# The first expert pass gets its token columns by one-hot products instead of a gather, and the router's choice for three of the four token blocks moves into the output projection

### What does this kernel compute?

```python
for l in range(DEPTH):                                    # DEPTH = 2
    mod = (cond @ w_ada[l] + b_ada[l])[:, None, :]
    sh1, sc1, g1, sh2, sc2, g2 = jnp.split(mod, N_MOD, axis=-1)
    h = rms_norm(x, norm1[l]) * (1.0 + sc1) + sh1
    x = x + g1 * hybrid_mixer(h, ...)                     # attention; ends in merged @ w_o
    h = rms_norm(x, norm2[l]) * (1.0 + sc2) + sh2
    x = x + g2 * grouped_moe(h, w_router, router_bias, w1[l], w3[l], w2[l])

def grouped_moe(h, w_router, router_bias, w1, w3, w2):    # 16 experts in 4 groups, width 512
    scores = jax.nn.sigmoid(h @ w_router)
    biased = scores + router_bias
    # the best group by the sum of its two best experts, then the best 2 experts of that group
    ...
    # each expert block gathers its tokens, runs
    #   (silu(xb @ w1[e]) * (xb @ w3[e])) @ w2[e]
    # and its rows, weighted, are added back to their tokens
```

### What does the change do?

- The normed rows of the second half are stored by chunk, so that a chunk of 128 columns is contiguous. Four matmuls per chunk, of the normed rows against a one-hot matrix of "token stands at place n of pass 0", leave pass 0's columns already turned in two PSUM banks; ScalarE scales them into `xsT`. The gather of pass 0, its eight transposes and its table of 16 small matmuls are gone.
- Sigmoid, choice, ranks and one-hots are done in two parts: blocks 0 to 2 during groups 6 and 7 of the output projection, block 3 behind it. Twenty-four of the 32 one-hot matmuls need only the first part.
- The table for the other ten passes (16 small matmuls) moves from ahead of pass 0 to the third chunk of its second half of up products.
- Layer 1's shift and scale rows, 32 matmuls of one column in layer 0, become four row sums behind pass 0's up products and reach `mod_c` through HBM. The products that nobody reads, in layer 1, are gone.
- The load of `w3` of the third expert no longer waits for the gather of pass 0; that of its `w1` waits for the one-hot products.

```diff
@@ order of the expert weight loads (SyncE)
                 wait(sp, xn_st, l * 64 + 64)
+                wait(sp, xo_r, l * 2 + 2)
                 load_w1(2, rank[2])
-                wait(sp, xg_s[0], l * (16 * gathers(0)) + 16)
                 wait(sp, lp4_r, l * NT + NT)
...
-                wait(pool, ft_s, l + 1)
                 wait(pool, x1, l * 8 + 8)
-                gather(0)
+                if l < DEPTH - 1:
+                    pool.dma_start(next_rows[0:P:32, :], b_ada_v[l + 1, 0]).then_inc(nb_s, 16)
                 wait(pool, tb_s, l * 2 + 1)
                 for p in range(1, 3):
                     gather(p)
+                if l < DEPTH - 1:
+                    wait(pool, nr_s, l + 1)
+                    pool.dma_start(mod_v[l + 1, 0], next_rows[0:P:32, :]).then_inc(nst_s, 16)
+                    wait(pool, nst_s, l * 16 + 16)
+                    pool.dma_start(mod_c[:, :, :], mod_d[l + 1, 0:2 * D].rearrange("(m c p) -> p m c", m=2, c=NC),
+                                   allow_slow_non_contiguous=True).then_inc(nc_ld, 16)
...
@@ ScalarE
+                    if t == NT - 2:
+                        if l:
+                            act.wait_ge(wx_s, 2 * l)
+                        A(warm_x[:, 0:1], ones[:, 0:1], ACT.Sigmoid).then_inc(wx_s, 1)
+                        scores(0, 0, NT - 1)
+                        A(warm_x[:, 1:2], ones[:, 0:1], ACT.Sqrt).then_inc(wx_s, 1)
...
-                tokens_out(l * TR + TR_X0, 0, 0)
+                for c in range(NC):
+                    if c % 4 == 0:
+                        act.wait_ge(xo_r, l * 2 + c // 4 + 1)
+                    A(xsT[:, 0, c, :], hot_bank(c)[:, c % 4 * P:(c % 4 + 1) * P], ACT.Identity,
+                      scale=scale2(c), bias=shift2(c)).then_inc(xa_s, 1)
...
@@ VectorE
+                dst = xn[:, t, :] if base % 2 == 0 else by_chunk(xn[:, t, :])
+                return TS(dst, x[:, t, :], rstd[:, t:t + 1], None, ALU.mult).then_inc(xn_s, 1)
...
+                def first_tokens(part, t0, t1):
+
+                    at, n = STATIC[0], t1 - t0
+                    v.wait_ge(rk_r, l * 2 + part + 1)
+                    TS(first_rank[:, t0:t1, 0], rank[:, t0:t1, at], 1.0, None, ALU.add)
+                    TS(first_rank[:, t0:t1, 1], rank[:, t0:t1, at + 1], float(FIRST_ROWS + 1), None, ALU.add)
+                    v.drain()
+                    STT(first_rank[:, t0:t1, 0], first_rank[:, t0:t1, 0], float(FIRST_ROWS), first_rank[:, t0:t1, 0], ALU.is_le, ALU.mult)
+                    v.drain()
+                    TT(first_oh[:, :, t0:t1, :], oh12.rearrange("p k (t e) -> p k t e", e=E)[:, :, t0:t1, at:at + 2],
+                       first_rank[:, t0:t1, :].unsqueeze(1).broadcast_to([P, 2, n, 2]), ALU.mult)
+                    v.drain()
+                    v.tensor_reduce(first_row[:, :, t0:t1], first_oh[:, :, t0:t1, :], X, ALU.add)
+                    v.drain()
+                    TT(first_tok[:, t0:t1], first_row[:, 0, t0:t1], first_row[:, 1, t0:t1], ALU.add)
+                    v.drain()
+                    for t in range(t0, t1):
+                        ins = TS(first_hot[:, t, :], iota_b, 1.0, first_tok[:, t:t + 1], ALU.add, ALU.is_equal)
+                    ins.then_inc(hs_s, 1)
...
-                    if n == 0 and t >= 2:
-                        finish_logits(t - 2)
+                    if k == 4:
+                        finish_logits(0)
+                    if k == 3:
+                        copy_partial(0)
+                    if k == 5:
+                        copy_partial(1)
+                    if k == 6:
+                        first_tokens(0, 0, NT - 1)
...
+                    if k == 5:
+                        copy_partial(2)
+                        v.wait_ge(lg_r, l * NT + 3)
+                        finish_logits(1)
+                        finish_logits(2).then_inc(lg_s, 1)
+                        choose(0, 0, NT - 1)
+                finish_logits(NT - 1).then_inc(lg_s, 1)
+                choose(1, NT - 1, NT)
+                first_tokens(1, NT - 1, NT)
...
@@ TensorE
+                        if k == 6 and c == 1:
+                            logits(1)
+                            x_transposes(2)
+                        if k == 6 and c == 4:
+                            partial_logits(2)
+                        if k == 6 and c == 6:
+                            logits(2)
+                        if k == 7 and c == 5:
+                            ranks(0, NT - 1)
...
+                def first_tokens(c, t0, t1):
+
+                    for t in range(t0, t1):
+                        ins = pe.matmul(hot_bank(c)[:, c % 4 * P:(c % 4 + 1) * P], xn[:, t, c * P:(c + 1) * P],
+                                        first_hot[:, t, :], start=False, stop=t == NT - 1 and c % 4 == 3)
+                    return ins
+
+                pe.wait_ge(hs_s, l * 2 + 1)
+                pe.wait_ge(xn_s, l * 2 * NT + NT + NT - 1)
+                pe.wait_ge(x1, l * 8 + 6)
+                for c in (0, 4):
+                    pe.matmul(hot_bank(c)[:, :], ones_b, utri_b[:, 0:1].broadcast_to([P, 512]), start=True, stop=False)
+                first_tokens(0, 0, NT - 1)
                 x_transposes(NT - 1)
+                for c in range(1, 3):
+                    first_tokens(c, 0, NT - 1)
                 partial_logits(NT - 1)
+                first_tokens(3, 0, NT - 1)
                 logits(NT - 1)
+                for c in range(4, NC):
+                    first_tokens(c, 0, NT - 1)
+                ranks(NT - 1, NT)
+                pe.wait_ge(hs_s, l * 2 + 2)
+                pe.wait_ge(xn_s, l * 2 * NT + NT + NT)
+                for c in range(NC):
+                    ins = first_tokens(c, NT - 1, NT)
+                    if c % 4 == 3:
+                        ins.then_inc(xo_r, 1)
...
+                def next_rows_sums():
+
+                    pe.wait_ge(nu_s, l * NX + NX)
+                    for q in range(4):
+                        ins = pe.matmul(bank[7][32 * q:32 * q + 1, :], ones[:, 0:1], nx_acc[:, q * 512:(q + 1) * 512], start=True, stop=True)
+                    ins.then_inc(nm_r, 1)
...
-                pe.wait_ge(xg_s[0], l * (16 * gathers(0)) + 16)
-                token_transposes(l * TR + TR_X0, 0, 0)
-                slot_table(PASSES, slot_of, chosen, ds_s, tp_r)
...
-                            if p == 0 and c == 4:
-                                pe.wait_ge(tr_e, g)
+                            if p == 0 and m == 0:
+                                pe.wait_ge(xa_s, l * NC + c + 1)
+                            if p == 0 and m == 1 and c == 2:
+                                slot_table(PASSES, slot_of, chosen, ds_s, tp_r)
                             ins = up_tiles(p, m, 4 + m, c)
                         ins.then_inc(done, 1)
+                    if p == 0 and l < DEPTH - 1:
+                        next_rows_sums()
                     if p + 1 < PASSES:
-                        pe.wait_ge(xg_s[(p + 1) % 2], l * (16 * gathers((p + 1) % 2)) + 16 * ((p + 1) // 2 + 1))
-                        token_transposes(g, p % 2, (p + 1) % 2)
+                        next_tokens(g, p, p + 1)
```

More of the change, by code:

```diff
@@ L48 @@
 ADA_IN = 2
-TR = 62
+TR = 60
 ROUNDS = 16
@@ L331, in trunk @@
         mod_acc = (reg_d[:, 0:2048], reg_a[:, 2048:4096])
-        wo_t = reg_f[:, 0:1024].rearrange("p (b n) -> p b n", b=2)
+        wo_t = reg_b[:, 4352:5376].rearrange("p (b n) -> p b n", b=2)
+        vb_flat = vb[:, :, :].rearrange("p t n -> p (t n)")
+        next_rows = vb_flat[:, 0:512]
+        first_hot = vb_flat[:, 512:1024].rearrange("p (t n) -> p t n", t=NT)
         sq_j = reg_f[:, 1024:2048]
@@ L366, in trunk, with by_chunk @@
         in_pass = reg_f[:, 1152:1152 + 8 * PASSES].rearrange("p (q n) -> p q n", n=PASSES)
+        def by_chunk(row):
+            return row.rearrange("p (c q) -> p q c", c=NC)
         def scale1(c):
@@ L417, in logit_bank, with hot_bank @@
         def logit_bank(t):
-            return bank[2 if t < NT - 1 else 3]
+            return bank[2]
         def wo_bank(k):
-            return bank[4 + k % 4]
+            return bank[4 + (k + 2) % 4]
+        def hot_bank(c):
+            return bank[6 + c // 4]
         c_in_s = sem("identity_and_norms_loaded")
@@ L441, in trunk @@
         nb_s = sem("next_bias_loaded")
+        nr_s = sem("next_mod_rows_ready")
+        nst_s = sem("next_mod_rows_stored")
+        nc_ld = sem("next_mod_columns_loaded")
         nl_s = sem("next_piece_loaded")
@@ L505, in trunk @@
         tb_s = sem("slot_table_ready")
[L506 to L508 removed]
+        wx_s = sem("sigmoid_and_root_tables_loaded_ahead")
+        hs_s = sem("first_pass_one_hots")
+        xo_r = sem("first_pass_tokens_psum_ready")
+        xa_s = sem("first_pass_tokens_copied")
         ord_s = sem("expert_order_ready")
@@ L918, in gather @@
                     b = p % 2
[L919 to L922, removed]
+                    if p >= 3:
```

(151 more changed lines are left out.)

83 lines of the change are left out of this document (32 added, 51 removed).

### What does the profiler show before the change?

How to read it: one execution, slowest core, us unless ns; L and a number is a source line. 1 busy time by engine, 2 the same in 40 slices (tenths; PEclk the granted TensorE clock), 3 DMA queues, 4 the chain that set the end, 5 groups by cost and what they waited for, 6 DMA issues and landing times.

```text
span 1484.7 us, 19647 instructions
## 1 busy us (share of the span) xinstructions
PE 1428.0 (96%) x7668; PEld 794.8 (54%) x7669; DVE 665.6 (45%) x1368; ACT 398.2 (27%) x934; POOL 73.8 (5%) x105
## 2 busy tenths in 40 slices
PE   5999999999998999999999999999999989999997
PEld 3666666777645343343346675677775433333333
DVE  6588865665634311111266788543332260111115
ACT  3237555100011222122041575430001122112212
POOL 0100000000000010110010000000000000011000
PEclk9999999999998899999999999999999999999999
DMA  9945115243364899999974703310306268999994
GB/s 333 367 171 159 62 66 215 91 118 104 120 262 151 313 412 403 415 429 427 383 273 187 211 22 114 115 43 1 113 0 275 84 265 358 414 402 419 429 425 189
DMA packets 101103, 346.77 MB, mean 234 GB/s; under 512 B 26598, under 2 KB 57430, under 8 KB 83536
## 3 DMA queue, kind: packets, MB, share of 16 engines
q1 hardware_dynamic: 75184, 305.67, 53.2%
q0 software_dynamic: 9040, 31.41, 5.5%
q10 hardware_dynamic: 16784, 8.39, 1.9%
HBM read 331.55 MB, written 21.00 MB: 237 GB/s over the span
## 4 chain that ended last, share of the span: by engine, by line
PE 92%; DVE 3%; ACT 2%; DMA 1%; issue 1%; DVEq 1%; POOLq 0%; ACTq 0%; SPq 0%
PE bank L2419 20%; PE bank L2108 13%; PE bank L2430 10%; PE bank L2038 9%; PE bank L2315 7%; PE bank L2155 7%; PE bank L2194 4%; PE bank L2250 2%; PE bank L2264 2%; PE bank L2223 2%; PE bank L1997 2%; PE bank L2214 2%; PE bank L2091 1%; PE bank L2384 1%; PE bank L1966 1%; PE bank L2255 1%
## 5 line engine op out<-in xcount | busy, mean ns | idle before, releaser
L2419 PE MATMUL bank<-ring,reg_b 128*32 128x512 f32 (+2 forms) x1312 | 269.5, 608 | 1.2 <-ACT reg_b L1207 1.2
L2419 PEld LDWEIGHTS bank<-ring,reg_b 128*32 128x32 f32 (+2 forms) x1312 | 86.9, 126 | 138.2 <-issue 135.7
L2430 PE MATMUL bank<-ring,reg_b 128*32 128x512 f32 (+2 forms) x768 | 141.5, 594 | 1.4 <-ACT reg_b L1219 1.4
L2038 PE MATMUL bank<-ring,hT 128*128 128x256 f32 (+3 forms) x448 | 128.4, 448 | 0.0
L2315 PE MATMUL bank<-ring,reg_b 128*128 128x512 f32 x256 | 113.0, 596 | 0.0
L2155 PE MATMUL bank<-reg_a,ring 128*128 128x512 f32 x256 | 112.7, 593 | 0.0
L1207 ACT ACTIVATE reg_b<-bank,cur 128x128 f32<-128x128 f32 x176 | 64.0, 470 | 161.1 <-PE bank L2384 161.1
L2038 PEld LDWEIGHTS bank<-ring,hT 128*128 128x128 f32 x448 | 84.9, 190 | 41.6 <-issue 14.7
L1830 DVE TENSOR_TENSOR reg_d<-bank,reg_c 128x512 f32<-128x512 f32 x44 | 30.3, 691 | 130.5 <-PE bank L2430 130.4
L2108 PE MATMUL bank<-hT,ring 128*128 128x256 f32 x384 | 88.1, 379 | 0.0
L1816 DVE TENSOR_TENSOR reg_b<-bank,reg_b 128x512 f32<-128x512 f32 x22 | 15.2, 692 | 159.6 <-ACT reg_b L1214 159.6
(11 more groups left out here) (355 smaller groups left out, 1968.0 us busy)
## 6 DMA issues: line engine op xcount, KB each, us to landing
ring<-in_w SPq DMA_DIRECT2D x72, 2048.0 KB, 14.2
ring<-in_w_ada SPq DMA_DIRECT2D x16, 2048.0 KB, 10.8
reg_a<-in_w SPq DMA_DIRECT2D x12, 2048.0 KB, 12.6
hT<-in_w SPq DMA_DIRECT2D x12, 2048.0 KB, 15.5
ring<-in_w_in SPq DMA_DIRECT2D x9, 2048.0 KB, 7.7
ring<-in_w_ada SPq DMA_DIRECT2D x16, 512.0 KB, 9.6
vb<-in_w_ada ACTq DMA_DIRECT2D x16, 512.0 KB, 3.9
ring<-in_w_o SPq DMA_DIRECT2D x4, 2048.0 KB, 9.2
```

The lines of the kernel that those rows point to most:

```text
L2038: ins = pe.matmul(bank[z_bank(k)][:, 0:n], hT[:, c, t * P:(t + 1) * P], w[:, c, :], start=c == 0, stop=c == NC - 1)
L2419: ins = pe.matmul(bank[bk][at:at + n, :], xsT[:, p % 2, c, at:at + n], slot(MOE_SLOT[j, m], NC, F)[:, c, :], start=c == 0, stop=c == NC - 1)
L2430: ins = pe.matmul(bank[6 + h][at:at + n, :], uT[:, c, at:at + n], slot(MOE_SLOT[j, 2], 4, D)[:, c, h * 512:(h + 1) * 512], start=c == 0, s ...
```

### What were the times without the change?

| what | value |
|---|---|
| median of 3 runs | 1485.18 us (1483.51 to 1486.98) |
| the profiled execution, its time / its span | 1486.46 us / 1484.7 us |
| TensorE (PE) busy | 1428.0 us, 96% of the span |
| VectorE (DVE) / ScalarE (ACT) / GpSimd (POOL) busy | 665.6 / 398.2 / 73.8 us |
| share of PE in the chain that ended last | 92% |
| granted TensorE clock, mean | 0.989 |
| HBM traffic | 331.55 MB read, 21.00 MB written, 237 GB/s over the span |
| DMA share of busy time, layer 0's experts: 510 to 540 / 540 to 570 / 690 to 720 us | 0.88 / 0.99 / 1.01 |
| granted clock, layer 0, 471 to 483 / 483 to 500 us; layer 1, 1196 to 1208 / 1208 to 1225 us | 0.54 / 0.72; 0.86 / 0.90 |
| the eight ScalarE copies that bring a pass's 128 columns into `xsT` | 2.91 us |

### Faster or slower?

New time over old: 1.0031, so close to no change.

| | before | changed |
|---|---|---|
| median of 6 runs | 1485.16 us (1483.51 to 1486.98) | 1491.09 us (1487.24 to 1492.10) |
| ratio, 95% interval | | 1.0031 [1.0021, 1.0041] |
| the profiled execution, its time / its span | 1486.46 / 1484.7 us | 1487.24 / 1485.5 us |
| mean granted clock of the profiled execution | 0.989 | 0.990 |

The change costs 0.3%. The profiled execution of the changed kernel is its fastest; the other five took 1489.93 to 1492.10 us at mean clocks of 0.987 to 0.989, and one of that kind was traced later (the run `again`).

The account below looks back on a forecast made before the run. TensorE was taken to bound the kernel; of 7 us gained per layer ahead of pass 0, 2 to 4 us would survive pass 1's gather, some 6 us in all: 1479 us, range 1471 to 1486, faster 0.72.

Parts of the forecast that it names:

- The serial stretch ahead of pass 0 gets shorter by 7 us per layer: Between projection and pass 0: table, HBM round trip and transposes leave; up products start at 480.2 instead of 487.09 us.
- The last eight one-hot products: Behind block 3's choice, ahead of pass 0: eight 128x128 products, 1.1 us, priced by eight transposes of 1.16 us.
- The stalls in the projection: Inside the output projection: turning block 2 and its logits among the matmuls adds 1.5 us of new stalls.
- TensorE wants pass 1's rows at 499 to 500 us: End of pass 0: TensorE asks for pass 1's gathered rows near 499 to 500 us.
- Pass 0's time of 16.6 us: Pass 0 on TensorE: takes 16.6 us as in the profile before, plus the moved table and layer 0's row sums.
- The table: The slot table moved into pass 0: adds 1.4 us to that pass.
- the row sums: Layer 0's row sums, in pass 0: add 1.8 us to that pass.
- The gather is issued at about 491 and lands at 501: Pass 1's gather: lands at 501, later if weight loads crowd it; transposes start near 501 instead of 503.6 us.
- The price of 9.8 us: Pass 1's gather: its transfer took up to 9.8 us in the kernel before.
- its strongest other way: Pass 1's gather behind three 2 MB loads: 14 us or more, each layer loses 1 to 2 us, 1488 us; slower 0.09.
- What follows the wait costs nothing more: Behind pass 1's gather: no term for slow clock; transposes 2 to 4 us earlier per layer give some 6 us in all.
- The weight stream follows: From pass 1 on: the weight stream, already busy to 0.99 or more, should just follow the earlier start.

Follow-up runs that it names:

- again: The changed kernel once more, unaltered, timed and traced beside three others on one chip: 1491.98 us, ratio 1.0038 to the kernel before.

### Why was the prediction wrong?

The prediction was 1479 us, faster; the kernel took 1491.09 us, slower by 0.3%. **The main cause: TensorE, now early at pass 1, waits 6.7 us in layer 0 and 7.2 to 7.4 us in layer 1 for the gather of pass 1's rows, and then works at half clock; the gather is issued 4 us later than before and takes 11.6 us because a 2 MB weight load is issued ahead of it and another during it.** With these loads held until the gather had landed, the wait was 1.6 and 2.2 us and the kernel took 1478.63 us. With pass 1 of layer 1 fed from rows that lay on the chip, so that this one wait was gone, it took 1481.06 us.

- **The serial stretch ahead of pass 0 gets shorter by 7 us per layer.** Right in kind: the up products began at 481.17 us instead of 487.09 (predicted 480.2), 5.9 us sooner, and 6.5 us sooner in layer 1. The last eight one-hot products were priced at 1.1 us by eight transposes; they are sixteen instructions in the trace, where the transposes are eight, and took 2.05 us in layer 1 and 2.90 in layer 0, there partly at half clock. The stalls in the projection had been allowed 1.5 us, and it ended 1.5 us later (467.55 against 466.02).
- **TensorE wants pass 1's rows at 499 to 500 us.** It did at 497.3. Pass 0's time of 16.6 us had been read from a stretch whose first 5 us ran at half clock (0.50 from 487 to 492 us); at full clock the same products take 8.79 + 5.36 = 14.2 us. The table took 0.5 us and not 1.4, the row sums 1.0 and not 1.8. An earlier arrival at a wait is worth nothing.
- **The gather is issued at about 491 and lands at 501.** This is the step that failed. It was issued at 492.37 and landed at 504.0. The price of 9.8 us had been read where only two weight loads were under way; the third was issued at 497, behind the gather. It hangs on pass 0's first half of up products, which the change moves up, so it came at 489.3, ahead of the gather, and the fourth at 496.7, during it. Without these two the gather took 6.5 us, with them 11.6. The prediction named this crowding as its strongest other way, with 14 us or more and 1 to 2 us lost per layer, 1488 us, and gave "slower" 0.09. With the table moved 3 us ahead the gather started 3.3 us sooner, still took 11.7, and the kernel took 1483.89 us. The Trainium skill, "DMA: Bandwidth & Descriptors", section "Issuing engines are not separate DMA queues", says that transfers issued by any engine run on the same 16 DMA engines and interleave; the 6.5 against 11.6 us agree.
- **What follows the wait costs nothing more.** This term was left out, and it makes the sign. The granted clock was 1.00 from 483 us through pass 0, TensorE then stood idle for 7 us, and it was 0.50 when the rows came: half clock, 1.2 GHz of 2.4. The transposes took 1.97 us instead of 1.16 and the first of pass 1's steps 0.85 to 0.90 instead of 0.43. In the first trace of layer 0 TensorE was free for pass 1 6.3 us sooner than before, and the last down products of the layer began 1.4 us later than before: the wait of 6.7 us cost 7.9 (the table below), so nearly all of the 1.4 is the clock. In a usual execution the same wait cost 9.5. The gap of before had its own price: the clock was 0.52 from 471 to 492 us in layer 0, and 0.86 and 0.90 around the choice in layer 1, where products that nobody reads filled the gap. Whether layer 1 loses more for having had less slow clock to give back is not shown: it lost 3.3 us against layer 0's 2.2 in a usual execution, and 0.3 against 0.5 in the fastest. The Trainium skill, "TensorE: Matmul & The Clock Gate", Part 1, gives the two levels as 1.2 and 2.4 GHz and says that one kernel can spend a different number of matmuls at the low one from run to run; two traces of this kernel, 1487.24 and 1491.98 us with nearly the same waits and mean clocks of 0.990 and 0.987, agree.
- **The weight stream follows.** Right: with a DMA share of 0.99 from 540 us on, TensorE waited for no weight in layer 0 even when pass 1 began 8 us earlier than in the changed kernel.

What a gap in front of pass 1 cost, from the point where TensorE is free for its transposes to the start of the layer's last down products, over the 228.8 us (layer 0) and 229.0 us (layer 1) that this stretch took in the two kernels whose pass 1 did not wait; the 5.1 has 0.4 us of waiting for a weight in it:

| kernel | layer 0: gap, cost (us) | layer 1: gap, cost (us) |
|---|---|---|
| changed, fastest execution | 6.7 idle, 7.9 | 7.2 idle, 8.5 |
| changed, usual execution | 6.7 idle, 9.5 | 7.4 idle, 9.9 |
| changed, table 3 us earlier | 3.3 idle, 5.1 | 4.1 idle, 5.8 |
| changed, third and fourth load held | 1.6 idle, 3.1 | 2.2 idle, 3.9 |
| changed, gap filled with products | 12.1 busy, 13.6 | 12.1 busy, 11.9 |

An idle gap cost 1.2 to 2.8 us more than it lasted, however long it was; a filled one nothing more in layer 1 and 1.5 us more in layer 0.

### What carries over to other kernels?

When a serial stretch is shortened, everything that was triggered by its end moves up too: list the transfers that hang on it and see which of them now stand ahead of the one that the next stage waits for. Here a load that was first read 43 us later (pass 2's up products, 531.98 us) was issued 3 us ahead of a gather that was needed in 5, and holding it back, with the one behind it, was worth 12.5 us. And a wait of 7 us in front of TensorE is to be priced at 8 to 10, since it comes back at half clock; a duration read at half clock, in turn, is too long an estimate for the same work at full clock.

### What was not expected of the hardware?

- Short idle times were followed by half clock as well. With the two loads held, TensorE idled 2.2 us in layer 1 and its transposes behind that took 1.97 us, at a clock of 0.50. In layer 0 it idled 1.6 us, the transposes still took 1.09 us, and half clock came behind two more waits of 1.25 and 0.58 us for ScalarE: pass 1's steps ran in 0.85 us from 502.6 to 505.1.
- Even with TensorE filled through the gap, half clock came once, later: in layer 0 the steps of pass 1 ran in 0.85 us from 513.1 to 515.7 us, behind the same two waits for ScalarE. In layer 1 of that kernel, and in both layers of the kernel before, the same waits (1.25 and 0.6 us) were followed by full clock. What decides it is not shown.
- A gather of 0.5 MB from GpSimd took 6.5 us with two 2 MB loads started 8 us ahead of it, 9.8 us with two started 4 us ahead of it (the kernel before), and 11.6 to 11.7 us with a third at 3 us ahead of it or 1 us behind it (489.04 against 490.00 with the table moved 3 us ahead) and a fourth during it.
